# Loop gathers, a shared bank and VectorE's order rearranged in a two-layer hybrid decoder trunk

## Chip, cores and metric

One core of a Trainium2 chip runs the whole program once. The metric is the device time in microseconds, lower is better. All data are f32 except for a few small masks.

## What is computed

The trunk has two identical layers over 256 tokens of width 1024. Each layer has three residual parts:

```
h = h + concat(o_nsa, o_conv, o_hgrn) @ w_out          # token mixing, 1024 wide
h = h + cross_attention(rmsnorm(h), rmsnorm(mem))      # 4 heads into 256 memory tokens
h = h + hier_moe(rmsnorm(h))                           # top-1 group, top-2 of 32 SwiGLU experts
```

Token mixing projects the normalised rows once and splits the columns among sparse attention (8 query heads, 2 key heads; compressed, selected and window branches, each with a softmax, weighted by a sigmoid gate), a short gated convolution, and a gated linear recurrence (HGRN2, 4 heads of 64). Each expert has 1024x1024 gate-and-up weights and 512x1024 down weights, 6.3 MB, and all 32 of a layer are read. The last step is a final RMSNorm.

## The kernel before

Five engines run instruction streams that are written out by hand and tied together by semaphores; the order of each stream is the order of the code. TensorE's block starts at line 512, ScalarE's at 1084, GpSimd's at 1307, VectorE's at 1410, SyncE's (all DMA) at 369. Each block loops over the two layers.

**Banks.** The eight PSUM banks are handed from use to use by the table `USES` (line 44). Entry n of a bank's list may be filled when all entries ahead of it are drained:

```
def bank_free(eng, l, use):
    b, n = PLACE[use]
    eng.wait_ge(drained[b], l * len(USES[b]) + (n + 1))
    return banks[b]
```

So two uses that stand next to each other in one list are serial: the second cannot be filled before an engine has copied out the first.

**Dense stages.** `scores(n)` (line 716) multiplies queries by keys for attention group n, `maxima(n)` and `normalise(n)` on VectorE (1584, 1594) and `exps(n)` on ScalarE (1187) make the softmax, `turn_probs(n)` (739) transposes the probabilities, `keep_pT(n)` copies one half out on ScalarE (1202) and the other on VectorE (1607), and `values(n)` (748) multiplies by the values. NN is 6: groups 0 to 5 are the mixing attention, NN and NN+1 the cross-attention. Between them TensorE does projections (`two_T`, `two_N`: cb, cc, hg, ch, hi) and the levels of the recurrence: `half_level(L)` (622) fills a bank pair, `level_mask` (1560) masks it into an accumulator, `level_q` (1549) steps the decay products. The last level is `off` (836 to 844), two half-banks; ScalarE drains it and `hi` at 1227 to 1231. The `av` product (851) needs both. `hg` goes through a sigmoid in three VectorE instructions, 1702 to 1705. In the cross-attention `turn("y", "cross", tt)` transposes the normalised rows (banks yT0 to yT3), `memory_values(tt)` and `cross_query(tt)` project. ScalarE drains memory values (memv), and only then does exps(NN).

**Expert loop.** The experts are taken in 16 pairs (line 1001), a larger and a smaller one: 64 slots of rows for the larger, 32 for the smaller. `gather(n, b)` (983) multiplies the normalised rows by a one-hot matrix into bank b (0 or 1), eight matmuls; VectorE's `gathered(n, b)` (1830) scales the result into half b of xg. The pair's gate-and-up matmuls run in two halves of the contraction, each with the small-expert group into bank 2 and the larger one's own group into bank 3. Before, gather(t, 1) stands in the middle of the first half and gather(t+1, 0) behind the second. Then come six transposes of the hidden rows, ScalarE's copy of them (1290), the down matmuls (1053 to 1067), VectorE and ScalarE's copies and the scatter back (1072).

Weights come as loads of 2 MB into six slots, a third set of them alternating with the dense buffers. SyncE issues them in a fixed order; each waits for the group of matmuls that frees its slot, the first ones of a pair for

```
ins.then_inc(small_read if half == 0 else efilled[2], 1)
...
ins.then_inc(half_read if half == 0 else efilled[3], 1)
```

Nine loads (ten in layer 1) are issued ahead of the loop while the cross-attention runs; the next is issued when small_read of the first pair is signalled.

Of the kernel before, what the change touches and what calls it, by code (L numbers as in the profile page):

```python
# [81 lines left out]
def hymba(nc, L, x, mem, w_units, w_gu, w_dn, norm_final,  # L82
# [9 lines left out]
    with ctx:  # L92
# [52 lines left out]
        def pcol(l, a, n):  # L145
            return par[:, l, a:a + n]
# [366 lines left out]
        def _(pe):  # L513
# [14 lines left out]
            for l in range(DEPTH):  # L528
# [49 lines left out]
                if l:  # L578
                    for b in (0, 1):
                        pe.wait_ge(edrained_of[l - 1][b], n_pairs + 2 - b)  # L580
                    for b in (2, 3):
                        pe.wait_ge(edrained_of[l - 1][b], n_pairs * 2 + 1)
                    pe.wait_ge(edrained_of[l - 1][7], n_pairs * 2 + 1)
                    pe.wait_ge(ev("memG"), l)
# [218 lines left out]
                scores(1)  # L803
# [9 lines left out]

                turn_probs(0)
# [18 lines left out]
                two_N("hi", dense[:, 1, 2048:4096].rearrange("p (k c) -> p k c", k=8), 0, 256, xnT)  # L833
                values(3)

# [3 lines left out]
                for c in range(2):  # L839
                    for half in range(2):  # L840
                        ch = slice(half * HD, (half + 1) * HD)
                        ins = mm(bks[half][:, c * P:(c + 1) * P], kt[1][ch, c, 0:P], qt[1][ch, c, P:256], True, True)
                        if c == 1:
                            bank_done(ins, f"off_{half}")
                scores(5)
# [4 lines left out]
                settled("off_0", "off_1", "hi")  # L850
# [77 lines left out]
                turn("y", "cross", 1)  # L928
                settled("cq0")
                scores(NN)  # L930
                bank_done(memory_values(1), "memv")
# [65 lines left out]
                gather(0, 0)  # L997
                wait("npass_ready")
                alone(pe)
                npass = pe.value_load(npass_i[0:1, 0:1], min_val=1, max_val=MAXP)  # L1000
                def pair(t, odd, slot_of):
# [3 lines left out]
                    for b in range(2):  # L1005
                        pe.wait_ge(edrained[2 + b], it * 2 + 1)
                    for half in range(2):
                        pe.wait_ge(edrained[half], t + 2)
# [10 lines left out]
                        if half == 0:  # L1019
                            gather(t, 1)  # L1020
# [25 lines left out]
                    ins.then_inc(efilled[6], 1)  # L1046

# [37 lines left out]
        def _(act):  # L1085
# [9 lines left out]
            for l in range(DEPTH):  # L1095
# [131 lines left out]
                bank_drained(drain("hi", [(hi_b, whole, 1.0)]), "hi")  # L1227
                for half in range(2):
                    use = f"off_{half}"
                    ao = A_[2].rearrange("p (c h) t -> p c h t", h=2)[:, :, half, :]  # L1230
                    bank_drained(drain(use, [(ao, lambda b: two(b[:, 0:256]), 1.0)]), use)
                exps(5)
# [178 lines left out]
        def _(dve):  # L1411
# [58 lines left out]
            for l in range(DEPTH):  # L1470
# [211 lines left out]

                normalise(0)
                maxima(1)
                level_mask("lv8", 4)
                level_q(32)
# [13 lines left out]
                normalise(3)  # L1700

# [4 lines left out]
                level_mask("lv64", 7)  # L1706
                maxima(4)
                keep_pT(3)

# [120 lines left out]
                def gathered(n, b):  # L1830
                    dve.wait_ge(efilled[b], n + 1)
                    g = bc(pcol(l, G_FFN + 4 * b, 4).unsqueeze(2), 4, ROWS)
                    V.tensor_tensor(xg[:, 4 * b:4 * b + 4, :], banks[b][:, 0:4 * ROWS].rearrange("p (d s) -> p d s", d=4),  # L1833
                                    g, MUL).then_inc(edrained[b], 1)

                gathered(0, 0)
# [22 lines left out]
                with dve.Fori(0, npass * PAIRS) as t:  # L1859
                    it = t  # L1860

                    gathered(t, 1)
# [12 lines left out]
                    gathered(t + 1, 0)  # L1875
# [129 lines left out]
```

## Time and profile before

| | |
|---|---|
| runs, us | 1367.99, 1371.49, 3233.67 (median 1371.49) |
| profiled execution, us | 1367.99 |
| its span, us | 1364.9 |
| TensorE busy | 1218.5 us, 89% |
| VectorE busy | 483.4 us, 35% |
| ScalarE busy | 246.2 us, 18% |
| HBM read | 453.53 MB, 333 GB/s over the span |

The span is that of the instructions; 3.1 us lie around it. The layers' expert loops run from about 238 to 682 us and from about 910 to 1351 us, the dense stages ahead of each. In rows of the timeline the first two numbers are start and duration in us, and what stands in brackets is the idle time of the engine before the row and what released it; x16 counts records, two for each matmul of f32 data. A matmul's records overlap their neighbours a little, so that the start of the next row is the better end of a group.

### The profile page before, as it was taken

To read this page: it belongs to the slowest core of one execution; us is meant where nothing else is said; L and a number is where in the kernel's file an instruction comes from. 1 tells how busy PE (TensorE), PEld (TensorE's weight loads), DVE (VectorE), ACT (ScalarE), POOL (GpSimd) and SP (SyncE) were. 2 spreads that over 40 slices of the span, in tenths; PEclk is the share of its full clock that TensorE was granted. 3 is DMA by queue.
4 is the path that set the end of the run, shared out by engine and by line. 5 is a ranking of instruction groups with operands and counts; after the bars stand their busy time and mean duration, and the time that the engine had idled before them with its cause. 6 is when DMAs were issued, how large, how long until landed. Compare 5 with 4: busy or idle time off the path is not lost.

```text
span 1364.9 us, 26014 instructions
## 1 busy us (share of the span) xinstructions
PE 1218.5 (89%) x10656; PEld 723.8 (53%) x10656; DVE 483.4 (35%) x1094; ACT 246.2 (18%) x573; POOL 77.5 (6%) x104
## 2 busy tenths in 40 slices
PE   7999997998898888898899999979999899898995
PEld 6978665444443444444488885644434444444442
DVE  4276326332322223222252663362222223222323
ACT  3022223111111111111120222221111111111111
POOL 0221200000000000000031230000000000000000
PEclk9999898999999999999999999979999999899998
DMA  8331348899999999999944113789999999999993
GB/s 360 114 140 62 124 183 372 338 427 429 430 428 427 429 430 429 427 428 429 416 181 151 52 63 124 312 341 428 429 427 428 429 429 428 428 428 429 429 427 158
DMA packets 33267, 455.27 MB, mean 334 GB/s; under 512 B 3776, under 2 KB 4160, under 8 KB 5312
## 3 DMA queue, kind: packets, MB, share of 16 engines
q1 hardware_dynamic: 33216, 454.59, 79.4%
q8 instruction: 31, 0.51, 0.1%
q14 instruction: 20, 0.16, 0.0%
HBM read 453.53 MB, written 1.05 MB: 333 GB/s over the span
## 4 chain that ended last, share of the span: by engine, by line
PE 63%; DMA 27%; DVE 4%; ACT 2%; issue 2%; SPq 1%; DVEq 0%; ACTq 0%
PE bank L515 60%; DMA share<-in_w_dn 24%; DMA streams<-in_w_gu 3%; DVE rest L1882 1%; PE bank L745 1%; SPq L391 1%; PE bank L574 1%; ACT rest L1290 1%; DMA share<-in_mem 0%; PE bank L1041 0%; DVE small L1588 0%; DVE h L1504 0%; ACT streams L1197 0%; ACT ring L1197 0%; ACT rest L1197 0%
## 5 line engine op out<-in xcount | busy, mean ns | idle before, releaser
L515 PE MATMUL bank<-share,rest 128*32 128x512 f32 (+1 forms) x2432 | 272.4, 528 | 51.9 <-DMA share<-in_w_dn 36.9
L515 PE MATMUL bank<-dense,rest 128*32 128x256 f32 (+2 forms) x1824 | 188.9, 476 | 8.4 <-DMA share<-in_w_gu 4.5
L515 PE MATMUL bank<-ring,rest 128*32 128x256 f32 (+1 forms) x1792 | 176.8, 482 | 3.3 <-DVE rest L1833 1.8
L515 PEld LDWEIGHTS bank<-share,rest 128*32 128x32 f32 x2432 | 99.1, 113 | 150.2 <-issue 119.1
L515 PE MATMUL bank<-streams,dense 128*128 128x256 f32 (+2 forms) x928 | 152.9, 339 | 1.8 <-ACT streams L1128 1.8
L515 PE MATMUL bank<-rest 96*128 96x512 f32 (+1 forms) x288 | 122.0, 579 | 34.2 <-DVE rest L1882 34.2
L515 PEld LDWEIGHTS bank<-rest,xhat 128*128 128x128 f32 x1056 | 126.1, 196 | 42.7 <-issue 42.7
L515 PEld LDWEIGHTS bank<-streams,dense 128*128 128x128 f32 (+1 forms) x928 | 132.9, 177 | 17.8 <-issue 3.5
L515 PE MATMUL bank<-rest,xhat 128*128 128x96 f32 x1056 | 137.0, 284 | 2.6 <-DVE rest L1791 2.6
L515 PEld LDWEIGHTS bank<-dense,rest 128*32 128x32 f32 (+1 forms) x1824 | 68.6, 111 | 116.6 <-issue 87.0
L515 PEld LDWEIGHTS bank<-ring,rest 128*32 128x32 f32 x1792 | 62.9, 111 | 106.8 <-issue 83.0
L1890 DVE TENSOR_TENSOR h<-h,bank 128x512 f32<-128x512 f32 x128 | 88.1, 688 | 57.3 <-PE bank L515 57.3
L1833 DVE TENSOR_TENSOR rest<-bank,par 128x384 f32<-128x384 f32 x66 | 36.8, 558 | 190.2 <-PE bank L515 190.2
L515 PEld LDWEIGHTS bank<-rest 96*128 96x128 f32 (+1 forms) x288 | 48.8, 189 | 95.5 <-issue 95.3
L1286 ACT ACTIVATE rest<-bank 64x512 f32<-64x512 f32 x32 | 18.8, 588 | 442.8 <-PE bank L515 442.8
L1873 DVE TENSOR_TENSOR rest<-rest,bank 64x512 f32<-64x512 f32 x64 | 35.7, 558 | 174.3 <-ACT rest L1286 148.0
L1879 DVE COPY rest<-bank 64x512 f32<-64x512 f32 x32 | 22.2, 693 | 178.1 <-PE bank L515 178.1
L515 PE MATMUL bank<-dense,ring 128*32 128x128 f32 (+1 forms) x384 | 63.6, 381 | 0.0
L1292 ACT ACTIVATE rest<-bank 64x512 f32<-64x512 f32 x32 | 18.9, 591 | 167.2 <-PE bank L515 167.2
L515 PEld LDWEIGHTS bank<-dense,ring 128*32 128x32 f32 (+1 forms) x384 | 31.3, 138 | 29.7 <-issue 29.7
L515 PE MATMUL bank<-dense,streams 128*128 128x256 f32 (+2 forms) x256 | 44.6, 332 | 0.0
L1286 ACT ACT_TABLE_LOAD x32 | 41.1, 1283 | 10.0 <-issue 5.0
(238 smaller groups left out, 988.7 us busy)
## 6 DMA issues: line engine op xcount, KB each, us to landing
share<-in_w_dn SPq DMA_DIRECT2D x64, 2048.0 KB, 18.7
ring<-in_w_gu SPq DMA_DIRECT2D x48, 2048.0 KB, 20.8
dense<-in_w_gu SPq DMA_DIRECT2D x48, 2048.0 KB, 23.7
share<-in_w_gu SPq DMA_DIRECT2D x24, 2048.0 KB, 22.0
dense<-in_w_units SPq DMA_DIRECT2D x18, 2048.0 KB, 9.4
streams<-in_w_gu SPq DMA_DIRECT2D x8, 2048.0 KB, 26.9
dense<-in_w_units SPq DMA_DIRECT2D x4, 1024.0 KB, 5.9
dense<-in_w_units SPq DMA_DIRECT2D x2, 1184.0 KB, 5.6
```

Of the source, the lines that this page charges most:

```text
L391: e = sp.value_load(order_i[0:1, bass.ds(pair * 2 + s % 2, 1)], min_val=0, max_val=E - 1)
L515: return pe.matmul(out_ap, lhsT=lhsT, rhs=rhs, start=start, stop=stop, skip_group_check=True)
L574: ins = pe.transpose(bk[:, d * P:(d + 1) * P], rows[:, tt, k * P:(k + 1) * P], ident)
L745: ins = pe.transpose(bk[:, c * P:(c + 1) * P], probs(n)[:, at:at + P], ident)
L1286: act.activation(sgate[UP, 0:512], banks[2][0:HD, 0:512], ACT.Silu).then_inc(edrained[2], 1)
L1290: act.activation(ht_b, banks[6][:, 0:384], ACT.Copy).then_inc(edrained[6], 1)
L1292: act.activation(ys[0:HD, 0:512], banks[4][0:HD, 0:512], ACT.Copy).then_inc(edrained[4], 1)
L1833: V.tensor_tensor(xg[:, 4 * b:4 * b + 4, :], banks[b][:, 0:4 * ROWS].rearrange("p (d s) -> p d s", d=4), g, MUL).then_inc(edrained[b], 1)
L1873: V.tensor_tensor(hid[UP, c0:c1], sgate[UP, c0:c1], banks[b][UP, 0:c1 - c0], MUL).then_inc(edrained[b], 1)
L1879: V.tensor_copy(ys[0:HD, 512:1024], banks[4][UP, 0:512]).then_inc(edrained[4], 1)
L1882: ins = V.tensor_copy(ys[2 * SLOTS:3 * SLOTS, q * 256:(q + 1) * 256], banks[5][q * SLOTS:(q + 1) * SLOTS, 0:256])
L1890: V.tensor_tensor(hh, hh, banks[b][:, 0:512], ADD).then_inc(edrained[b], 1)
```

## The change

Five places of the code are moved; no instruction is added or removed except that a pair of gathers is hoisted ahead of the loop.

1. Expert loop: gather(t, 1) leaves the first half; gather(t+1, 1) stands behind the transposes, gather(0, 1) ahead of the loop. VectorE's gathered takes both halves in one place, and the pair's first matmul waits for both.
2. `off` is filled ahead of `hi`, on TensorE, in bank 1's list and in ScalarE's drains.
3. scores(1) goes behind half_level(8) and the compressed-branch matmuls; VectorE masks lv8 and steps level_q(32) ahead of normalise(0) and maxima(1).
4. VectorE's sigmoid of hg goes behind the mask of lv64, maxima(4) and keep_pT(3).
5. Cross-attention: memory_values(1) goes ahead of scores(NN), and yT2 and yT3 exchange banks.

```diff
 USES = {
-        "wo0", "wo2", "yT0", "cq0", "yT3", "co0", "co2", "zT2"],
-    1: [..., "lv32_1", "lv64_1", "hi", "off_1",
-        "wo1", "wo3", "yT1", "yT2", "cq1", "co1", "co3", "zT3", "pos"],
+        "wo0", "wo2", "yT0", "cq0", "yT2", "co0", "co2", "zT2"],
+    1: [..., "lv32_1", "lv64_1", "off_1", "hi",
+        "wo1", "wo3", "yT1", "yT3", "cq1", "co1", "co3", "zT3", "pos"],
...
                 bank_done(ins, "cmp_t")
-                scores(1)
                 half_level(8)
...
+                scores(1)
                 turn_probs(0)
...
                 turn_probs(3)
-                two_N("hi", dense[:, 1, 2048:4096].rearrange("p (k c) -> p k c", k=8), 0, 256, xnT)
-                values(3)
                 wait("qt128")
                 wait("kt128")
                 bks = [bank_free(pe, l, f"off_{half}") for half in range(2)]
...
+                two_N("hi", dense[:, 1, 2048:4096].rearrange("p (k c) -> p k c", k=8), 0, 256, xnT)
+                values(3)
                 scores(5)
                 turn_probs(4)
                 values(4)
-                settled("off_0", "off_1", "hi")
+                settled("off_0", "hi")
...
                 turn("y", "cross", 1)
+                bank_done(memory_values(1), "memv")
                 settled("cq0")
                 scores(NN)
-                bank_done(memory_values(1), "memv")
                 cross_query(1)
...
                 gather(0, 0)
+                gather(0, 1)
                 wait("npass_ready")
...
                     for b in range(2):
+                        pe.wait_ge(edrained[b], t + 2)
                         pe.wait_ge(edrained[2 + b], it * 2 + 1)
                     for half in range(2):
-                        pe.wait_ge(edrained[half], t + 2)
...
                         ins.then_inc(small_read if half == 0 else efilled[2], 1)
-                        if half == 0:
-                            gather(t, 1)
...
                     ins.then_inc(efilled[6], 1)
+                    gather(t + 1, 1)
```

ScalarE and VectorE:

```diff
                 keep_pT(3)
-                bank_drained(drain("hi", [(hi_b, whole, 1.0)]), "hi")
                 for half in range(2):
                     use = f"off_{half}"
                     ao = A_[2].rearrange("p (c h) t -> p c h t", h=2)[:, :, half, :]
                     bank_drained(drain(use, [(ao, lambda b: two(b[:, 0:256]), 1.0)]), use)
+                bank_drained(drain("hi", [(hi_b, whole, 1.0)]), "hi")
...
+                level_mask("lv8", 4)
+                level_q(32)
                 normalise(0)
                 maxima(1)
-                level_mask("lv8", 4)
-                level_q(32)
                 keep_pT(0)
...
                 normalise(3)
+                level_mask("lv64", 7)
+                maxima(4)
+                keep_pT(3)
 
                 wait_drained(dve, l, "hg")
                 link(V.tensor_scalar(hgs_b, hgs_b, 1.0, None, ADD))
                 link(V.reciprocal(hgs_b, hgs_b))
                 link(V.tensor_tensor(hgs_b, hgs_b, hgr_b, MUL))
-                level_mask("lv64", 7)
-                maxima(4)
-                keep_pT(3)
-
                 normalise(4)
...
-                gathered(0, 0)
+                gathered(0)
...
-                    gathered(t, 1)
                     dve.wait_ge(onehot_ready, t + 1)
...
-                    gathered(t + 1, 0)
+                    gathered(t + 1)
                     dve.wait_ge(efilled[7], it * 2 + 1)
```

On TensorE, behind turn_probs(3) of layer 0 and of layer 1 (L745 are the transposes of probabilities, `dense,streams` x16 is the projection hi, `ring,share` x8 is values(3), `share` 128x128 x4 is off, `share` 128x256 x4 is scores(5)), in brackets the semaphores waited for:

```order
+L515 MATMUL bank<-share 128x128 [waits bank0_drained,bank1_drained,kt,qt]
+L515 MATMUL bank<-share 128x128 x3
 L515 MATMUL bank<-dense,streams 128x256 [waits bank1_drained]
 L515 MATMUL bank<-dense,streams 128x256 x15
 L515 MATMUL bank<-ring,share 64x128 [waits bank5_drained,bank4_drained]
 L515 MATMUL bank<-ring,share 64x128 x7
-L515 MATMUL bank<-share 128x128 [waits bank0_drained,bank1_drained,kt,qt]
-L515 MATMUL bank<-share 128x128 x3
 L515 MATMUL bank<-share 128x256 [waits bank3_drained,bank2_drained]
```

off has moved past hi and values(3); hi's wait for bank 1 to be drained now stands right behind off's filling of it.

On VectorE, in front of the attention's second group (L1568 and L1552/L1557 are the mask lv8 and level_q(32), L1599 and L1603 the start of normalise(0), L1588 maxima(1), L1609 keep_pT(0)):

```order
+L1568 COPY_PREDICATED share<-lvmask,bank 128x4x128 x2
+L1552 TENSOR_TENSOR share<-share 128x512
+L1557 TENSOR_TENSOR share<-share 128x8x32
 L1599 RECIPROCAL small<-small 128x8
 L1603 TENSOR_TENSOR small<-small,gate 128x8
```

The mask and the level step have moved ahead of the scaling that turn_probs(0) waits for.

On TensorE, the entry of the loop in layer 0 (L515 with `rest,xhat` are gathers, L1000/L1001 the read of the number of passes, `ring,rest` 32x512 the first small-expert group, L359 and L1008 are waits):

```order
 L515 MATMUL bank<-rest,xhat 128x96 x7
-L1000 TENSOR_LOAD npass_i [waits npass_ready]
-L1000 ISA x2
+L515 MATMUL bank<-rest,xhat 128x96 [waits ebank1_drained_0]
+L515 MATMUL bank<-rest,xhat 128x96 x7
+L1001 TENSOR_LOAD npass_i [waits npass_ready]
+L1001 ISA x2
 L1078 UNCONDITIONAL_BRANCH
 L1078 ISA
-L1008 REGISTER_ALU [waits ebank3_drained_0,ebank2_drained_0]
-L359 ISA [waits ebank0_drained_0]
+L1008 ISA [waits ebank0_drained_0]
+L359 ISA [waits ebank3_drained_0,ebank1_drained_0,ebank2_drained_0]
```

The second gather now stands in front of the first expert matmul, which waits for banks 0 and 1 both.

## Rows read from the trace of the kernel before

**Rows 1.** Page, part 2: DMA engines' busy tenths in 40 slices.

```profile
DMA  8331348899999999999944113789999999999993
```

**Rows 2.** Windows: stretch, length, busy us; last three: clock, DMA share, GB/s.

```profile
230.00:245.00 15.00, 11.11 (x67) 6.69 (x68) 9.09 (x50) 1.50 (x2) 0.00 (x0) 0.60 0.31 129
...
400.00:500.00 100.00, 90.00 (x850) 42.31 (x852) 26.76 (x53) 12.43 (x22) 0.00 (x0) 0.97 1.01 429
...
240.00:242.00 2.00, 2.00 (x12) 0.45 (x8) 1.66 (x9) 0.00 (x0) 0.00 (x0) 0.53 0.00 0
```

**Rows 3.** Timeline of SyncE's queue: first loads issued inside layer 0's loop.

```profile
244.31 4.16 SPq L388 DMA_DIRECT2D ring<-in_w_gu  x2
```

**Rows 4.** Timeline of TensorE: late in layer 0's loop.

```profile
618.28 5.37 PE L515 MATMUL bank<-share,rest 128*32 128x512 f32 x64 [0.87 <-ACT rest L1290]
...
671.30 2.02 PE L515 MATMUL bank<-rest,xhat 128*128 128x96 f32 x16
...
675.99 5.37 PE L515 MATMUL bank<-share,rest 128*32 128x512 f32 x64 [1.92 <-DMA share<-in_w_dn]
```

**Rows 5.** Timeline of TensorE: the last down group of layer 1.

```profile
1344.38 5.37 PE L515 MATMUL bank<-share,rest 128*32 128x512 f32 x64 [0.97 <-ACT rest L1290]
```

**Rows 6.** Timelines of TensorE and VectorE: entry of layer 0's loop.

```profile
233.29 3.70 PE L515 MATMUL bank<-rest,xhat 128*128 128x96 f32 x16 [1.28 <-DVE rest L1791]
237.91 5.58 PE L515 MATMUL bank<-ring,rest 128*32 128x512 f32 x32 [0.91 <-DVE rest L1833]
...
237.10 0.56 DVE L1833 TENSOR_TENSOR rest<-bank,par 128x384 f32<-128x384 f32 x1 [1.34 <-PE bank L515]
```

**Rows 7.** Timeline of TensorE: scores(NN), memory_values(1), turn_probs(NN).

```profile
198.07 1.13 PE L515 MATMUL bank<-rest 64*128 64x256 f32 x8
199.13 3.72 PE L515 MATMUL bank<-ring 128*128 128x256 f32 x16
...
207.15 1.09 PE L745 MATMUL bank<-cst,rest 128*128 128x128 f32 x8 [0.72 <-DVE rest L1605]
```

**Rows 8.** Timeline of VectorE: maxima and scaling of group NN+1.

```profile
209.33 1.29 DVE L1588 TENSOR_REDUCE small<-bank 128x2 f32<-128x512 f32 x2 [0.36 <-PE bank L515]
...
213.10 1.22 DVE L1605 TENSOR_TENSOR streams<-streams,small 128x1024 f32<-128x1024 f32 x1
```

**Rows 9.** Timelines: TensorE (scores(1), turn_probs(0)), VectorE (lv8, keep_pT(0)).

```profile
98.23 1.16 PE L515 MATMUL bank<-share 64*128 64x128 f32 x16
...
102.80 1.04 PE L745 MATMUL bank<-cst,ring 128*128 128x128 f32 x8
...
101.19 1.35 DVE L1568 COPY_PREDICATED share<-lvmask,bank 128x512 f32<-128x512 uint8 x2
...
103.94 0.69 DVE L1609 COPY ring<-bank 128x512 f32<-128x512 f32 x1
```

**Rows 10.** Timeline of TensorE: the projection hi, and values(4).

```profile
137.41 7.17 PE L515 MATMUL bank<-dense,streams 128*128 128x256 f32 x32
...
151.37 1.09 PE L515 MATMUL bank<-ring,share 128*64 128x128 f32 x16 [3.05 <-ACT ring L1087]
```

**Rows 11.** Timeline of VectorE: the reciprocal of hg, and maxima(4).

```profile
131.17 3.35 DVE L1704 RECIPROCAL share<-share 128x512 f32<-128x512 f32 x1
...
137.25 1.27 DVE L1588 TENSOR_REDUCE small<-bank 128x2 f32<-128x512 f32 x2
```

**Rows 12.** Timeline of ScalarE: keep_pT(3), and the drains of off.

```profile
140.57 0.61 ACT L1087 ACTIVATE ring<-bank 128x512 f32<-128x512 f32 x1
...
146.28 0.66 ACT L1087 ACTIVATE share<-bank 128x256 f32<-128x256 f32 x2 [1.07 <-PE bank L515]
```

**Rows 13.** TensorE: values(5) of layer 0; values(4), values(5) of layer 1.

```profile
164.54 1.09 PE L515 MATMUL bank<-ring,share 128*64 128x128 f32 x16
...
826.74 1.09 PE L515 MATMUL bank<-ring,share 128*64 128x128 f32 x16 [3.04 <-ACT ring L1087]
...
836.62 1.09 PE L515 MATMUL bank<-ring,share 128*64 128x128 f32 x16
```

More of the change, by code:

```diff
@@ L579, in _ @@
                     for b in (0, 1):
-                        pe.wait_ge(edrained_of[l - 1][b], n_pairs + 2 - b)
+                        pe.wait_ge(edrained_of[l - 1][b], n_pairs + 2)
                     for b in (2, 3):
@@ L1829, in _, with gathered @@
                 own("npass_ready", V.tensor_copy(npass_i[0:1, 0:1], r_np[0:1, :]))
[L1830 to L1834, printed above, removed]
-                gathered(0, 0)
+                def gathered(n):
+                    for b in range(2):
+                        dve.wait_ge(efilled[b], n + 1)
+                        g = bc(pcol(l, G_FFN + 4 * b, 4).unsqueeze(2), 4, ROWS)
+                        V.tensor_tensor(xg[:, 4 * b:4 * b + 4, :], banks[b][:, 0:4 * ROWS].rearrange("p (d s) -> p d s", d=4),
+                                        g, MUL).then_inc(edrained[b], 1)
+                gathered(0)
                 wait("route_exp")
```

2 rows, old and new, of the table USES are left out of this document.

## The prediction

> **What bounds the kernel now.** I read the page's DMA line first, then windows over loop and dense stages, SyncE's queue, and last the timelines of TensorE, VectorE and ScalarE at the edited places. Of its 40 slices [rows 1] the ones inside the two expert loops stand at 9, the ones of the dense stages at 1 to 8. So the program has two regimes. In the loop the DMA engines are full: share 1.01, 429 GB/s over 100 us [rows 2]. 96 expert loads of 2.097 MB go into each layer; at 429 GB/s one takes 4.89 us. Ahead of the loop DMA is nearly idle: share 0.31 from 230 to 245 us, because the first nine loads have landed and the tenth waits for the first slot that TensorE gives back. SyncE issues it at 244.31 [rows 3]. The other 87 loads at 4.89 us make 425.3 us; the last has landed when TensorE starts on it at 675.99 [rows 4], 431.7 us after 244.31. The 6 us over the product are start and latency; nothing in between is idle. So a layer lasts as long as: time to the first returned slot, plus about 431 us that TensorE cannot shorten, plus a tail. Edits in the loop body are worth what they do to its first returned slot and its last pair; edits in the dense stages are paid in full wherever TensorE (or what it waits for) is the chain, as in nearly all of them.
>
> **The loop body.** gather(t+1,1), eight matmuls, moves from behind the first half's small-expert matmuls to behind the transposes. One gather takes 2.02 us [rows 4]. In a pair that TensorE bounds it would fill the wait for ScalarE's copy of the hidden rows, 0.87 us (the row at 618.28 in [rows 4]); in a pair that waits for the down weights it fills 1.92 us of a wait (at 675.99 in [rows 4]). Neither makes a load come sooner: I cost the loop at 0. If that cover is gone, 32 pairs give 0.9 us each (a rival below). The gather of the last pair, whose result is thrown away, is free in layer 0 (the transposes end 1.92 us ahead of 675.99, and 2.0 us more make 676.1). In layer 1 the down weights are there already and the wait is for ScalarE, 0.97 us [rows 5]; 2.0 in its place costs +1.0 us. Bounds: 0 to +2.0.
>
> **The entry of the loop.** Now both gathers come before the first expert matmul, and it needs both halves of xg. gather(0,0) takes 3.70 us at 233.29, not 2.02, because the clock is at its lower level, 1.2 GHz, until nearly 242 (0.53 of full speed from 240 to 242 [rows 2, 6]). The second gather ends near 233.29 + 7.36 = 240.65 against 237.0; VectorE's multiply behind it starts at 240.75 and takes 0.56 (the row at 237.10 in [rows 6]), so the first expert matmul starts at about 241.55 and not 237.91. Before, 4.1 us of its group's 5.58 [rows 6] ran at the lower clock, which is 2.05 us of work at full clock, and 1.5 us at full clock: 3.55 in all. From 241.55 only 0.45 us are slow (0.22 of that work), so 0.45 + 3.33 = 3.8 us, and the slot is returned at about 245.35 and not 243.49: +1.9 us a layer. Lower bound 1.2 (the clock is back sooner, since TensorE now has no pause), upper 3.7 (it is back no sooner than behind this group). VectorE's routing chain behind the multiply is late by 3.7 us; its results are wanted only behind the second half of the first pair.
>
> **The cross-attention.** Scores(NN) now stand behind memory_values(1), not ahead of it, and the first transposes of yT now go to bank 0, which ScalarE must empty of cq0. That is 0.4 us on TensorE: yT2 cannot start before ScalarE's copy is over, where before only yT3 was held. Then: memory_values(1) 3.6 us, scores 1.1 us [rows 7], so the scores end at 198.45 + 3.6 + 1.05 = 203.1 instead of 199.2. What used to hold exps(NN) was ScalarE's drain of the memory values, queued ahead of it. Now it is the scores' own chain, whose length I take from the twin group behind it: maxima at 209.33, scaling over at 213.10 + 1.22 = 214.32, 4.99 us [rows 8]. 203.1 + 5.0 = 208.1 instead of 207.15 [rows 7]: +1.0 us a layer; bounds 0 to +1.5.
>
> **Scores(1) and VectorE's order around level 8.** VectorE now masks lv8 and steps level_q(32) ahead of normalise(0). Before, normalise(0) was over long before its probabilities were wanted at 102.80, where TensorE had no idle time [rows 9]. Now VectorE waits for half_level(8), which starts where scores(1) did, at 98.23, and takes the same 1.16 us [rows 9]; mask and level take 103.94 - 101.19 = 2.75 us [rows 9]; normalise 1.65 us (1.22 as in rows 8, and two small ones). With 0.15 for the semaphore that gives 99.4 + 0.15 + 2.75 + 1.65 = 103.95. TensorE's work up to turn_probs(0) is the same as before, so it stands still from 102.8 to 104.0: +1.2 us a layer; bounds 0.8 to 1.6. Exps(1) and keep_pT(0) are late as well, but 7 us of the cc projection cover them.
>
> **hi behind off.** This is the largest term. Both off_1 and hi live in bank 1. Before, hi came first and bank 1 was free at 137.41 [rows 10]. Now off_1 fills it at once (0.55 us: both off banks have half the matmuls of a level's 1.16), and hi waits until ScalarE has drained off_1. ScalarE's order is exps(4), keep_pT(3), off_0, off_1, hi. From VectorE's maxima(4) to ScalarE's keep_pT(3) it takes 140.57 - 137.25 = 3.32 us [rows 11, 12], keep_pT(3) and both off drains (0.61 and 0.66, overlapping a little) 1.2 more [rows 12]. Maxima(4) starts at 136.75 now, half a microsecond earlier: the sigmoid of hg (some 5 us of VectorE, 3.35 of them the reciprocal at 131.17 [rows 11]) has gone from ahead of mask lv64 to behind keep_pT(3). So off_1 is free at about 136.75 + 3.32 + 1.2 = 141.3, and TensorE, through with off at 137.95, stands still for 3.35 us. hi (7.1 us), values(3) and scores(5) follow; all is 3.4 us late. Bounds: 2.5 (ScalarE gets at it sooner) to 3.7. The sigmoid in its new place ends near 144.0 and normalise(4) near 145.7, before turn_probs(4) at 151; its move is worth nothing of itself. Moving hi away from in front of turn_probs(4) removes no stall either: the 3.05 us wait at 151.37 [rows 10] runs from scores(5) over maxima and exps to keep_pT(4), and moves along whole. Unit 10, which waits for hi, is loaded some 10 us before it is used.
>
> **Sum.** A layer: 1.2 + 3.4 + 1.0 + 1.9 = 7.5 us; two layers 15.0, and 1.0 for the tail: 16.0. Then the clock. The same work, from values(4) to values(5), took 164.54 - 151.37 = 13.2 us in layer 0 and 836.62 - 826.74 = 9.9 us in layer 1, each after a wait of 3.0 us [rows 10, 13]: the clock fell to its lower level in one and not in the other, and a fall costs up to 3.3 us. The new wait ahead of hi is 3.35 us, in both layers. By the one fall in two that these rows show I add one fall, +3.3 (none: 0, or -3.3 if the old one goes too; all four waits: +9.9). 1367.99 (the profiled execution: span 1364.9 and 3.1 around it) + 16.0 + 3.3 = 1387.3. The median of the runs shown is 1371.49, 0.3% higher; I predict from the profiled one: 1387, which is 1.4% above it.
>
> The Trainium skill (TensorE: Matmul & The Clock Gate, "HAM oscillation — how this bites in real kernels") describes a kernel whose TensorE stands waiting between bursts, and in which the clock gate throttles again at each of them. Rows 13 agree for one of two. By it every such wait costs its fall, the rival below.
>
> **Rivals.**
> (a) The clock falls at every long wait: 16.0 + 9.9 us, and where the clock also does not return until behind the first expert group, 1.8 us more in each layer: 1367.99 + 29.5 = 1397.5, slower by over 2%. For: the layer-0 fall, and the long stretch at the lower clock ahead of each loop [rows 2, 6]. Against: layer 1's wait without one. It decides from three falls on with the late return.
> (b) The loop is bound by TensorE after all, and 0.9 us a pair is won: 32 x 0.9 = 28.8, less 16.0: 1355, faster than before. For: in pairs like the one at 618.28 [rows 4] the chain runs over ScalarE and not over a load. Against: DMA share 1.01 over stretches that hold such pairs [rows 2]. It wins from 0.5 us a pair on.
> (c) ScalarE or bank 1 is free sooner than I read, and the wait ahead of hi doesn't arise: 16.0 - 6.8 = 9.2, 1377. Against: the bank's list names off_1 just ahead of hi.
>
> **How the numbers follow.** Forecast 0.74; (a) 0.11; (b) 0.04; (c) 0.11. A measurement of this kernel tells some 2% from no change, 27 us. Slower by over 2%: most of (a) and little of the forecast, 0.09; faster by over 2%: below even (b), 0.01; within: 0.90. The range goes from (c) less a little to (a): 1375 to 1398.
>
> **What would show it.** In the changed profile: TensorE's hi projection released by ScalarE's drain of off_1 after over 3 us (wrong if under 1); turn_probs(0) released by VectorE's scaling about 1.2 us late; turn_probs(NN) about 1 us later after the scores' chain; the first returned slot 1.9 us later against gather(0,0); DMA at 429 GB/s all through both loops and the loops as long as before from first returned slot to last load. If the loops are shorter, (b) holds and my account of the bound is wrong.

## The result, and the profile after

The changed kernel takes 1392.38 us (median of 4 runs, 1387.20 to 1393.35), the kernel before 1370.78 beside it: ratio 1.0156, 95% interval [1.0121, 1.0193]. The forecast was 1387 in a range of 1375 to 1398. The profiled execution took 1389.85 us with a span of 1387.8, 22.9 us over that of before; its mean granted clock is 0.960 against 0.970.

The timeline of TensorE after the change, layer 0, at the places that the prediction names (start, duration, and in brackets the idle time ahead of the group with what ended it):

```profile
98.76 0.38 PE L801 MATMUL bank<-cst,ring 128*128 128x128 f32 x2
99.70 1.16 PE L515 MATMUL bank<-share 64*128 64x128 f32 x16 [0.56 <-ACT rest L1087]
...
105.40 1.09 PE L745 MATMUL bank<-cst,ring 128*128 128x128 f32 x8 [0.97 <-DVE ring L1605]
...
139.06 1.04 PE L745 MATMUL bank<-cst,ring 128*128 128x128 f32 x8
140.04 0.71 PE L515 MATMUL bank<-share 64*128 64x128 f32 x8
144.17 8.86 PE L515 MATMUL bank<-dense,streams 128*128 128x256 f32 x32 [3.42 <-ACT share L1087]
...
155.29 1.04 PE L745 MATMUL bank<-cst,ring 128*128 128x128 f32 x8
159.38 1.97 PE L515 MATMUL bank<-ring,share 128*64 128x128 f32 x16 [3.05 <-ACT ring L1087]
...
173.61 1.10 PE L515 MATMUL bank<-ring,share 128*64 128x128 f32 x16
...
206.64 1.07 PE L574 MATMUL bank<-cst,xhat 128*128 128x128 f32 x8 [0.56 <-ACT rest L1087]
...
217.31 1.09 PE L745 MATMUL bank<-cst,rest 128*128 128x128 f32 x8 [1.32 <-DVE rest L1605]
...
243.46 5.51 PE L515 MATMUL bank<-rest,xhat 128*128 128x96 f32 x32 [1.28 <-DVE rest L1790]
249.86 5.75 PE L515 MATMUL bank<-ring,rest 128*32 128x512 f32 x65 [0.90 <-issue]
```

Every row that answers to one of before is read by its start. Turn_probs(0), 102.80 before [rows 9], is at 105.40. Hi, at 137.41 before [rows 10], follows off (140.04) only after 3.42 us of waiting for ScalarE, and takes 8.86 us instead of 7.17. Values(5), 164.54 before [rows 13], is at 173.61: +9.07. Turn_probs(NN), 207.15 before [rows 7], is at 217.31: +10.16. Both gathers together start at 243.46, 10.17 after the 233.29 of [rows 6]. From there to the last pair of layer 0 the distance does not grow, as the timeline of SyncE's queue shows (the first load into a returned slot, in layer 0):

```profile
254.32 2.07 SPq L388 DMA_DIRECT2D ring<-in_w_gu  x2
```

It answers to 244.31 of before [rows 3]: +10.01. So the price is made in the dense stages and carried unchanged through the loop up to its last pair. Windows of the kernel after show the loop as full as in [rows 2], and the clock at the waits (last three columns: granted clock, DMA share, GB/s):

```profile
144.00:148.00 4.00, 3.83 (x10) 3.10 (x11) 3.86 (x5) 0.12 (x1) 3.71 (x4) 0.58 0.00 0
158.00:168.00 10.00, 8.62 (x48) 8.29 (x49) 2.24 (x4) 2.37 (x7) 0.00 (x0) 0.52 0.67 285
...
246.00:248.00 2.00, 2.00 (x15) 2.00 (x15) 0.56 (x1) 0.84 (x1) 0.00 (x0) 0.73 0.01 4
248.00:250.00 2.00, 1.10 (x13) 0.97 (x16) 0.93 (x4) 0.44 (x1) 0.00 (x0) 1.00 0.00 0
400.00:500.00 100.00, 88.44 (x831) 42.47 (x833) 28.95 (x55) 15.35 (x26) 0.00 (x0) 0.97 1.01 428
```

Granted 0.5 is 1.2 GHz, 1.0 is 2.4 GHz. TensorE runs at the lower level through most of the first 4 us of hi and through the stretch behind values(4); ahead of the loop it comes back to the upper level between 246 and 248, before the first expert group starts at 249.86.

ScalarE's timeline shows what stood ahead of off's drain, for which hi waited:

```profile
141.15 0.48 ACT L1197 ACTIVATE ring<-bank,small 128x256 f32<-128x256 f32 x1 [4.60 <-DVE small L1591]
...
142.96 0.61 ACT L1087 ACTIVATE ring<-bank 128x512 f32<-128x512 f32 x1
143.44 0.68 ACT L1087 ACTIVATE share<-bank 128x256 f32<-128x256 f32 x2
```

TensorE was through with off at 140.75. ScalarE began the four exponentials of exps(4) at 141.15, released by VectorE's maxima, then copied for keep_pT(3) at 142.96 and drained both halves of off at 143.44. Hi started at 144.17.

Layer 1 repeats this. From TensorE's timeline after the change:

```profile
830.61 8.86 PE L515 MATMUL bank<-dense,streams 128*128 128x256 f32 x32 [3.41 <-ACT share L1087]
845.82 1.09 PE L515 MATMUL bank<-ring,share 128*64 128x128 f32 x16 [3.05 <-ACT ring L1087]
...
859.00 1.09 PE L515 MATMUL bank<-ring,share 128*64 128x128 f32 x16
...
1365.34 2.02 PE L515 MATMUL bank<-rest,xhat 128*128 128x96 f32 x16
1367.30 5.37 PE L515 MATMUL bank<-share,rest 128*32 128x512 f32 x64
```

From values(4) to values(5) it is 13.18 us now against 9.88 before [rows 13]: a fall of the clock that layer 1 did not have in the profiled execution of before. The last down group is 22.92 us later than in [rows 5], with no wait, right behind the gather whose result is thrown away.

The account, by the differences between equal places of the two timelines, in us:

| term | layer 0 | layer 1 | both |
|---|---|---|---|
| scores(1) and lv8 (the transposes at L801 to turn_probs(0)) | 1.76 | 1.75 | 3.5 |
| hi behind off (turn_probs(3) to turn_probs(4)), less 1.7 of clock | 3.65 | 3.62 | 7.3 |
| cross-attention (first transposes of yT to turn_probs(NN)) | 1.09 | 1.09 | 2.2 |
| loop entry (first gather to first returned slot) | -0.16 | -0.04 | -0.2 |
| last gather of layer 1, exposed | | 1.0 | 1.0 |
| clock: ahead of the first row above, net | 0.8 | | 0.8 |
| clock: during hi (8.86 for 7.17) | 1.7 | 1.7 | 3.4 |
| clock: values(4) to values(5) | 1.06 | 3.30 | 4.4 |
| clock: last pair of the loop | 1.7 | -1.7 | 0 |

The edits come to 13.8 and the clock to 8.6; with 0.5 in small differences that is the 22.9. The table compares one profiled execution of each kernel. The largest clock entry, 3.30 in layer 1, is a fall that is missing in the profile of before and present in nearly every other profile (see the scores(1) experiment), so it belongs to that execution of before more than to the change.

### The profile page after: what moved, and what is told of

Its sections match the earlier page's. It is cut to its first block, busy times and chain, and to the rows that moved or that the text cites. A ratio compares the mean times of both kernels' runs of the same rounds, so it can differ in the third digit from the quotient of the medians.

```text
span 1387.8 us, 26060 instructions
## 1 busy us (share of the span) xinstructions
PE 1228.5 (89%) x10688; PEld 731.5 (53%) x10688; DVE 487.7 (35%) x1096; ACT 246.6 (18%) x573; POOL 77.4 (6%) x104
## 4 chain that ended last, share of the span: by engine, by line
PE 56%; DMA 34%; DVE 5%; ACT 2%; issue 2%; SPq 1%; DVEq 0%; ACTq 0%
PE bank L515 53%; DMA share<-in_w_dn 17%; DMA share<-in_w_gu 14%; DMA streams<-in_w_gu 3%; PE bank L745 1%; SPq L391 1%; DVE small L1588 1%; DVE rest L1881 1%; PE bank L574 1%; ACT ring L1197 1%; DMA share<-in_mem 0%; PE bank L1040 0%; DVE h L1504 0%; ACT streams L1197 0%; ACT rest L1197 0%
## 5 line engine op out<-in xcount | busy, mean ns | idle before, releaser
L515 PE MATMUL bank<-share,rest 128*32 128x512 f32 (+1 forms) x2432 | 280.1, 533 | 31.2 <-DMA share<-in_w_dn 31.2
L515 PE MATMUL bank<-dense,rest 128*32 128x256 f32 (+2 forms) x1824 | 188.5, 479 | 13.5 <-DMA share<-in_w_gu 9.3
L515 PE MATMUL bank<-ring,rest 128*32 128x256 f32 (+1 forms) x1792 | 175.9, 479 | 19.3 <-DMA share<-in_w_gu 17.5
L515 PEld LDWEIGHTS bank<-share,rest 128*32 128x32 f32 x2432 | 92.0, 114 | 134.9 <-issue 93.6
L515 PE MATMUL bank<-streams,dense 128*128 128x256 f32 (+2 forms) x928 | 154.1, 341 | 1.8 <-ACT streams L1128 1.8
L515 PE MATMUL bank<-rest 96*128 96x512 f32 (+1 forms) x288 | 122.0, 579 | 34.4 <-DVE rest L1881 34.4
L515 PEld LDWEIGHTS bank<-streams,dense 128*128 128x128 f32 (+1 forms) x928 | 133.4, 177 | 18.6 <-issue 4.1
L515 PE MATMUL bank<-rest,xhat 128*128 128x96 f32 x1088 | 140.9, 284 | 2.6 <-DVE rest L1790 2.6
L515 PEld LDWEIGHTS bank<-dense,rest 128*32 128x32 f32 (+1 forms) x1824 | 70.8, 112 | 132.2 <-issue 101.1
L515 PEld LDWEIGHTS bank<-rest,xhat 128*128 128x128 f32 x1088 | 130.1, 196 | 18.1 <-issue 16.0
L515 PEld LDWEIGHTS bank<-ring,rest 128*32 128x32 f32 x1792 | 66.6, 111 | 131.0 <-issue 97.0
L515 PEld LDWEIGHTS bank<-rest 96*128 96x128 f32 (+1 forms) x288 | 48.7, 189 | 95.9 <-issue 95.8
L515 PE MATMUL bank<-dense,ring 128*32 128x128 f32 (+1 forms) x384 | 64.1, 383 | 0.0
L515 PE MATMUL bank<-dense,streams 128*128 128x256 f32 (+2 forms) x256 | 47.9, 348 | 6.8 <-ACT share L1087 6.8
L515 PEld LDWEIGHTS bank<-dense,streams 128*128 128x128 f32 x256 | 42.3, 200 | 11.6 <-ACT share L1087 7.2
L515 PEld LDWEIGHTS bank<-dense,ring 128*32 128x32 f32 (+1 forms) x384 | 31.6, 139 | 30.0 <-issue 30.0
```

What stands on the lines that cost most here:

```text
L515: return pe.matmul(out_ap, lhsT=lhsT, rhs=rhs, start=start, stop=stop, skip_group_check=True)
```

## The experiments

Every time below has runs of the kernel before beside it on its own chip (medians 1369.67 to 1371.64), so that a difference between two changed kernels from different chips can be off by up to 2 us. The first five cut the change into parts.

**The change without hi's part.** The bank list, TensorE's and ScalarE's order of hi and off are as before; all else is changed.

> The change with its second part undone: hi ahead of off again on TensorE, in bank 1 and on ScalarE; everything else as changed. Theory (bank 1 makes hi wait for ScalarE's drain of off_1, and the clock falls at that wait): the two waits of 3.4 us go, and with them one fall each of 1.7 us, so about 10 us under the changed kernel: 1380 (1376 to 1383). Rival (the loop gathers or the late scores cost most of it): no more than 3 us under, 1389. Clock rival (the falls are chance and not tied to the wait): 6.8 us under, 1385.

Measured: 1380.31 us (1379.74 to 1381.45, 4 runs), ratio 1.0073 [1.0057, 1.0090]. Hi follows at 139.49 us without a wait. Hi's part in the whole change is 1392.4 - 1380.3 = 12.1 us, not the 6.8 of the sum. Part 4 of the change, the sigmoid's move, was never run alone; it is in this kernel, and from turn_probs(0) to turn_probs(4) that takes 44.32 us in both layers against 44.48 and 44.49 before, so it is worth 0.2 us at most at its place.

**Hi's part alone.**

```diff
-                two_N("hi", ...)
-                values(3)
                 (both off banks)
+                two_N("hi", ...)
+                values(3)
-                bank_drained(drain("hi", [(hi_b, whole, 1.0)]), "hi")
                 (drains of off_0, off_1)
+                bank_drained(drain("hi", [(hi_b, whole, 1.0)]), "hi")
```

> The kernel before with the second part of the change alone (off ahead of hi). Theory: 2 x 3.4 us of waiting plus up to 1.7 us of clock in each layer, and up to 3.3 more in layer 1 where the later wait may now cost a fall: 7 to 14 us over before, 1378 to 1385, hi released by ScalarE after 3.4 us. Rival (the loop): within 2 us of before.

Measured: 1385.29 us (1383.94 to 1386.88, 4 runs), ratio 1.0110 [1.0092, 1.0128]. TensorE's timeline, layer 0:

```profile
137.26 1.04 PE L745 MATMUL bank<-cst,ring 128*128 128x128 f32 x8
...
142.65 9.82 PE L515 MATMUL bank<-dense,streams 128*128 128x256 f32 x32 [3.57 <-ACT share L1087]
...
154.73 1.04 PE L745 MATMUL bank<-cst,ring 128*128 128x128 f32 x8
```

That is 14.7 us over the kernel before, just above the expected 7 to 14. The wait is the predicted one, but from turn_probs(3) to turn_probs(4) it takes 17.47 us for 10.88 before: 3.6 for the wait, 2.65 for hi at the lower clock. With the 12.1 us above, hi is the largest part by either measure.

**The gathers alone** (both ahead of the first expert group, in the loop behind the transposes).

```diff
                 gather(0, 0)
+                gather(0, 1)
...
-                        if half == 0:
-                            gather(t, 1)
...
+                    gather(t + 1, 1)
```

> The kernel before with the first part alone (both gathers ahead of the loop and behind the transposes). My prediction's step: first returned slot 1.9 us later in each layer, last pair of layer 1 1.0 us longer: 4.8 us over before. What the changed trace suggests instead: first slot as early as before, because the clock comes back during the second gather: 1 to 3 us over before, with first slot within 0.3 us of before counted from the first gather. Rival (the loop is bound by TensorE and the filled wait is won): 10 us or more under before.

Measured: 1370.79 us (1369.82 to 1376.61, 10 runs), ratio 1.0008 [0.9992, 1.0025]: no difference, and at most 3.4 us more. The rival of 0.9 us a pair is out, and so is the predicted cost of 4.8 us. The 1.0 us of the last gather in layer 1 is too small to be told from nothing here. Windows of this kernel, and then of the kernel before, over the same 4 us at the loop's entry:

```profile
236.00:238.00 2.00, 2.00 (x12) 2.00 (x11) 0.56 (x1) 1.08 (x1) 0.00 (x0) 0.50 0.02 4
238.00:240.00 2.00, 1.30 (x11) 1.13 (x10) 0.63 (x3) 0.20 (x1) 0.00 (x0) 0.99 0.00 0
```

```profile
236.00:238.00 2.00, 1.09 (x9) 0.88 (x12) 0.83 (x4) 1.00 (x1) 0.00 (x0) 0.50 0.02 4
238.00:240.00 2.00, 2.00 (x12) 0.56 (x16) 1.73 (x9) 0.28 (x1) 0.00 (x0) 0.50 0.00 0
```

With the gathers back to back TensorE works without a pause from 233.22, and the clock is up at 238; before, it stood 0.91 us between gather and first group [rows 6], and the clock was up only near 242. The first returned slot comes at 244.66 for 244.31, 0.4 us later counted from the first gather, a little more than the 0.3 expected. What the second gather costs, the earlier return of the clock gives back all but that. The other profiles bear it out, with two layers in each of 12 kernels. Where two gathers stand back to back the granted clock is up again 3.6 to 4.8 us after the first one's start in nine cases and after 6.8 in one, always ahead of the first group. Where one gather and the pause stand there it is up after 7.5 to 10.5 us in all 14. From the first gather to the first returned slot it takes 11.3 us in the mean of the ten and 11.05 in the mean of the 14.

**Scores(1) and lv8 alone.**

```diff
-                scores(1)
                 half_level(8)
...
+                scores(1)
                 turn_probs(0)
...
+                level_mask("lv8", 4)
+                level_q(32)
                 normalise(0)
                 maxima(1)
-                level_mask("lv8", 4)
-                level_q(32)
```

> The kernel before with the third part alone (scores(1) behind half_level(8); VectorE masks lv8 ahead of normalise(0)). Theory: turn_probs(0) waits about 1 us for VectorE's scaling, half_level(8) 0.6 us for ScalarE's drain of cb, which shares bank 1 with it: 1.75 us a layer, 3.5 us over before, 1374. Rival (the shift is absorbed by the later waits, which are at fixed distances from other engines' work): within 0.7 us of before.

Measured: 1377.81 us (1376.44 to 1379.33, 4 runs), ratio 1.0061 [1.0041, 1.0081]: 8.1 us where 3.5 stand in the sum. TensorE's timeline, layer 0:

```profile
98.72 1.16 PE L515 MATMUL bank<-share 64*128 64x128 f32 x16 [0.56 <-ACT rest L1087]
...
104.43 1.09 PE L745 MATMUL bank<-cst,ring 128*128 128x128 f32 x8 [0.97 <-DVE ring L1605]
...
153.06 1.97 PE L515 MATMUL bank<-ring,share 128*64 128x128 f32 x16 [3.05 <-ACT ring L1087]
```

At its place the edit costs 1.75 us in each layer, as in the whole change. Much of the rest is clock far behind it: the window from 156 to 160, behind values(4), whose wait is the same 3.05 us as before, reads

```profile
156.00:160.00 4.00, 4.00 (x21) 4.00 (x21) 0.00 (x0) 0.00 (x0) 0.00 (x0) 0.50 0.48 201
```

and from values(4) to the first transposes of yT it takes 38.5 us in layer 0 and 38.6 in layer 1, against 37.0 and 33.7 in the profiled execution of before.

Layer 1 of that execution of before is the exception. In layer 1 of the kernel with the gathers alone, values(4) and values(5) are 13.15 us apart, as in layer 0, and not 9.88:

```profile
827.24 1.09 PE L515 MATMUL bank<-ring,share 128*64 128x128 f32 x16 [3.04 <-ACT ring L1087]
...
840.39 1.09 PE L515 MATMUL bank<-ring,share 128*64 128x128 f32 x16
```

Nine of the profiled kernels have this wait of 3.04 or 3.05 us, in two layers each. It was followed by the lower clock in 17 of the 18 cases; the only one without is layer 1 of before. The price has two sizes. From values(4) to the first transposes of yT it takes 33.7 us without a fall. It takes 37.0 us in seven cases, in which values(4) itself still runs in 1.09 or 1.10 us, and 38.1 to 38.6 in ten, in which values(4) is slow already (1.33 to 1.98 us). The kernel with the gathers alone, whose time equals that of before, has 37.0 in both layers; against it 3.1 of the 4.6 us that scores(1) costs beyond its place lie here. What decides between the two sizes was not found, nor where the other 1.5 us are.

**Cross-attention alone.**

```diff
-        "wo0", "wo2", "yT0", "cq0", "yT3", ...
+        "wo0", "wo2", "yT0", "cq0", "yT2", ...
...
+                bank_done(memory_values(1), "memv")
                 settled("cq0")
                 scores(NN)
-                bank_done(memory_values(1), "memv")
```

> The kernel before with the fifth part alone (memory_values(1) ahead of scores(NN), banks of yT2 and yT3 exchanged). Theory: 1.1 us a layer, 2.2 us over before, 1373; transposes wait 0.56 us for ScalarE's drain of cq0, turn_probs(NN) 1.3 us for the scores' chain. Rival (it costs nothing alone): within 0.5 us.

Measured: 1374.58 us (1369.45 to 1377.99, 5 runs), ratio 1.0035 [1.0010, 1.0060]. In the trace it is 1.09 us a layer, as expected. The 2.7 us beyond these 2.2 are not explained: five runs that spread over 8.5 us leave them uncertain, and the fall behind values(4) in layer 1 is there in the kernel with the gathers alone too, whose time equals that of before.

The four parts that were run alone cost 0.2, 14.7, 8.1 and 4.9 us, some 28 together, and the whole change 21.6. At its place each part costs about what it costs there in the whole change; what the parts cost in clock does not add up.

**Hi's part, with ScalarE's order mended.** This asks whether hi's price is its place or ScalarE's queue.

```diff
-                exps(4)
-                keep_pT(3)
                 for half in range(2):
...
                     bank_drained(drain(use, ...), use)
+                exps(4)
+                keep_pT(3)
                 bank_drained(drain("hi", [(hi_b, whole, 1.0)]), "hi")
```

> The second part alone, as in the run before it, but ScalarE drains off_0 and off_1 ahead of exps(4) and keep_pT(3). Nothing else differs and hi still follows off_1 in bank 1. Theory (the wait is ScalarE's queue, and the falls of the clock hang on its length): hi waits under 1 us instead of 3.57, runs in 7.2 us at full clock, and the kernel is 2 us or less over before: 1371 to 1374, 12 us under the run with the second part alone. Rival (sharing the bank itself, or hi's late place ahead of turn_probs(4), costs the time): 1382 or more.

Measured: 1374.98 us (1373.77 to 1375.45, 5 runs), ratio 1.0038 [1.0024, 1.0052]: 10.3 us under the kernel with hi's part alone, and 5.3 over the kernel before, where the theory had 2 or less. TensorE's timeline, layer 0:

```profile
138.93 7.17 PE L515 MATMUL bank<-dense,streams 128*128 128x256 f32 x32 [0.71 <-ACT share L1087]
```

The wait is 0.71 us, and hi has its 7.17 us back. So it is the four exponentials and the copy ahead of the drain in ScalarE's queue that make the price, with bank 1 as the tie; hi's place behind off as such costs 1.07 us a layer. The other 3.2 us over before were not traced to one place; in layer 0 the fall behind values(4) is of the larger size (38.6 us).

**The same in the whole change.**

> The changed kernel with one line moved: ScalarE drains off ahead of the exponentials of probabilities 4, not behind them. On the kernel with hi's part of the change alone this took 10.3 us off (1385.3 to 1375.0). Theory (hi's price is ScalarE's order of work, not the position of hi or off as such): 1392.4 - 10.3 = about 1382 us, 1380 to 1385, near the change without hi's part (1380.3); hi waits under 1 us and runs its keys in 7.2 us at full clock in both layers. Rival (in the whole change the clock has other places to fall, so the gain is given back): 1388 us or more with hi's wait gone all the same.

Measured: 1381.33 us (1372.81 to 1385.42, 8 runs), ratio 1.0067 [1.0041, 1.0093]: 11.1 us under the change, as the theory has it. The wait is 0.74 us and hi takes 7.17 in both layers.

**The wait at values(4), filled.** Its 3.05 us stood in the kernel before as well. Four of the six k-steps of wo's first group go ahead of values(4).

```diff
+                (waits for the operands and for bank 0)
+                for k in range(4):
+                    mm(banks[0][:, 0:512], mixT[:, k, 0:P], ..., k == 0, False)
                 values(4)
...
-                out_proj("wo0", 0, 6, 7, mixT, 0, w_mix(0))
+                out_proj("wo0", 4, 6, 7, mixT, 0, w_mix(0))
```

> The kernel before, with the first four of the eight k-steps of the output projection wo0 moved ahead of values(4), where TensorE waits 3.05 us for ScalarE in both layers; the result is unchanged. Theory (dense stages are paid in full, and a long wait also costs the clock): 3.05 us less in each layer and the fall of 3.3 us in layer 0 gone: 6 to 9.5 us under before, 1361 to 1365. Rival (the loads bound these stages too, or the wait only moves to values(5)): within 2 us of before.

Measured: 1367.47 us (1364.02 to 1372.05, 10 runs), ratio 0.9978 [0.9962, 0.9995]: 3.1 us under before, where 6 to 9.5 were expected. Five of the ten runs took 1364.0 to 1365.6 us at a mean granted clock of 0.970 to 0.972, the other five, the profiled one among them, 1369.4 to 1372.1 at 0.965 to 0.969. In the profiled one the wait came back one group on:

```profile
162.25 1.98 PE L515 MATMUL bank<-ring,share 128*64 128x128 f32 x16 [3.24 <-DVE ring L1611]
```

Now values(5) waits for VectorE's copy of its probabilities, which stood behind another wait in VectorE's queue. Behind it the clock falls again in both layers: 0.61 is granted from 162 to 170, and 0.79 from 839 to 847 in layer 1.

**Both filled.** On top of it, VectorE's copy for values(5) goes ahead of its wait for the squares of o, and four k-steps of wo's second group go in behind values(5).

> The kernel with four k-steps of wo0 ahead of values(4), and now also VectorE's keep_pT(5) ahead of the wait for the squares of the recurrence's output, and four k-steps of wo1 between values(5) and the transposes of hgrn_o. The result is unchanged. In the first such run the 3.05 us wait moved to values(5), 3.24 us, behind VectorE's keep_pT(5). Theory: that wait goes without a new one, 3 us a layer and with them falls of the clock of up to 3.3 us: 1359 to 1364. Rival (the wait moves on to the transposes of hgrn_o or to wo0's last steps): 1366 to 1368, as before this step.

Measured: 1359.22 us (1356.02 to 1359.49, 4 runs), ratio 0.9924 [0.9907, 0.9942]: 10.5 us under the kernel before, the fastest of all. TensorE's timeline from turn_probs(4) to the first transposes of yT, in layer 0 of the kernel before and then of this one:

```profile
147.28 1.04 PE L745 MATMUL bank<-cst,ring 128*128 128x128 f32 x8
...
188.38 0.60 PE L574 MATMUL bank<-cst,xhat 128*128 128x128 f32 x4
```

```profile
146.82 1.04 PE L745 MATMUL bank<-cst,ring 128*128 128x128 f32 x8
147.70 3.60 PE L515 MATMUL bank<-dense,ring 128*128 128x512 f32 x8
151.23 1.09 PE L515 MATMUL bank<-ring,share 128*64 128x128 f32 x16
152.25 2.89 PE L515 MATMUL bank<-share 128*128 128x64 f32 x24
...
181.56 0.60 PE L574 MATMUL bank<-cst,xhat 128*128 128x128 f32 x4
```

41.10 us become 34.74, with no wait and the 24 matmuls of the row at 152.25 in 2.89 us where a fallen clock makes them 5.38. Of the 6.4 us the wait is 3.05; the other 3.3 were clock. In layer 1, where the profile of before has the wait and no fall, 37.80 become 34.74: the wait alone.

**The same on the whole change.**

> The changed kernel with the edits of e8_wo_fill2 on top: four k-steps of wo's first group ahead of values(4), VectorE's eviction of the keys of 5 ahead of its wait for the squares, and four k-steps of wo's second group between values(5) and the hot part. The changed kernel ran at 1392.4 us; these edits took 10.5 us off the kernel before (1369.7 to 1359.2). Theory (the waits stand one behind the other on TensorE, so what one edit takes off and another puts on simply add): 1392.4 - 10.5 = about 1382 us, 1379 to 1385; in the trace the wait of 3.05 us at values(4) and that at values(5) are gone, hi still waits about 3.4 us and its projection of keys still takes 8.9 us instead of 7.2 because the granted clock falls there. Rival (the costs share one cause, the clock, so that with hi's wait and its fall left in place the clock falls further down as well and the fill brings little): 1389 us or more, with the fall of half a layer's attention (granted clock near 0.5 around the values of 5) still there in both layers.

Measured: 1375.90 us (1374.51 to 1378.02, 5 runs), ratio 1.0046 [1.0027, 1.0065]. That is 16.5 us under the change, more than the 10.5 expected. The same stretch takes 34.74 us here too, in both layers, against 42.16 and 41.11 in the change: 13.8 saved there by the profiles, where the kernel before saved 9.4, because the changed kernel's profile pays the fall in both layers and the one of before in one. So the costs do not simply add, as the theory had it. Hi keeps its wait and its lower clock (3.40 and 8.61 us in layer 0), and no fall comes behind it, so the rival is out as well.

## Why the prediction was right in direction and range, and where its steps failed

**The loop is set by DMA: right.** From the first returned slot to TensorE's start on the last pair's second gate-and-up half it is 421.70 us before (244.31 to 666.01) and 421.94 after (254.32 to 676.26), at 429 and 428 GB/s; in layer 1 it is 417.11 and 417.28. And the gathers alone change nothing. Rival (b) is refuted.

**The entry of the loop, +1.9 a layer: the step that failed.** It measured -0.16 and -0.04, outside its own bounds of 1.2 to 3.7. The step took the clock's return near 242 as a fixed moment, with the longer gather running into it. The runs showed that the return moves with TensorE's own pause: gathers back to back without a stop brought it back before the first group, 4 to 5 us earlier here, and ahead of the first group in all ten cases of the profiles. The prediction had put "the clock is back sooner" at its lower bound and valued it at 0.7 us; it was worth 2.0.

**Scores(1), +1.2 a layer: mis-sized, 1.75.** The VectorE chain was right: 4.55 us predicted from the end of half_level(8) to turn_probs(0), 4.54 measured (100.86 to 105.40). Left out was the 0.56 us wait ahead of half_level(8). Its second half writes bank 1, from which ScalarE must first have drained cb; scores(1) used to cover that drain.

**Cross-attention, +1.0: right**, 1.09, with both signs it named (yT2 held by ScalarE for 0.56 us, probabilities by VectorE's scaling for 1.32).

**Hi behind off: the wait right, its whole price not.** 3.35 us were predicted and 3.42 and 3.41 came. What came with it is the lower clock during hi itself, 1.7 us in each layer; the sum had put the clock at one of two waits only. The part alone and the part taken out give 14.7 and 12.1 us, the waits 6.8. Rival (c) is refuted: the wait arose in every kernel with ScalarE's old order.

**The tail, +1.0: right**, with the gather at 1365.34 in the place of a wait of 0.97 us. It shows in the timeline only; in runs it is within the noise.

**The clock: +3.3 predicted, 8.6 measured.** Reading rows 13 as "one fall in two" took one execution for the frequency: over all profiles it was 17 of 18. It also set out from an execution of before that had escaped one fall, and 3.3 of the 8.6 are that fall. In the changed kernel all four waits, at hi and at values(4), were followed by the lower level, as rival (a) had it; its late return of the clock, behind the first expert group, was wrong. Rival (a)'s first half, 9.9, is nearer to what the four waits cost (3.4 + 4.4) than the forecast's 3.3. The changed kernel's median is 5.4 us above the forecast of 1387, 2.8 of them because the forecast set out from 1367.99 and not from the median of before. That it came as near is in part luck: the 3.8 us of a cost that did not exist covered part of 5.3 of clock.

The Trainium skill (TensorE: Matmul & The Clock Gate, "HAM oscillation — how this bites in real kernels") has the gate throttle again at each wait between bursts. In the changed kernel the trace agrees, 4 of 4 at 3.05 to 3.42 us; in the kernel before it agrees for one of two at 3.05 us [rows 13]. Over all profiles it agrees for the six waits at hi of 3.39 to 3.57 us and for 17 of the 18 at values(4). Filling the waits removed the falls in both layers in both kernels that did so. That the falls cause the 3.3 us behind a wait is shown by the fill; why one wait of 3.04 us was not followed by a fall when 17 like it were, and why the falls have two sizes, stays open.

## What to carry to other kernels

When work is moved behind another use of the same PSUM bank, read the draining engine's queue from its front: the price is what stands ahead of the drain, and moving the drain up gave 10 to 11 us back here. Look also for what the moved work used to cover, such as the drain of cb. And where TensorE sets the pace, count a wait of about 3 us on it as the wait plus the clock, here 3.3 to 4.9 us behind a wait of 3.05; independent matmuls put into it pay twice, but check where the wait reappears, as it did at values(5) with 3.24 us.

## What was unexpected of the hardware

The length of the wait alone does not say whether the clock falls. In the last pairs of the loop a wait of 2.17 us ahead of 1333.66 in the kernel before was followed by a granted clock of 0.52, and one of 2.34 us ahead of 1357.36 in the changed kernel by 1.00. Windows right behind each, kernel before and then after:

```profile
1334.00:1337.00 3.00, 3.00 (x20) 1.00 (x16) 0.00 (x0) 0.00 (x0) 0.00 (x0) 0.52 1.00 426
```

```profile
1358.00:1361.00 3.00, 3.00 (x32) 1.10 (x28) 0.00 (x0) 0.00 (x0) 0.00 (x0) 1.00 1.00 426
```

And an edit can cost clock in a place far from its own: the scores(1) part alone cost 3.5 us where it stands and 4.6 elsewhere, though the wait at values(4) was as long as before. The profile that one reads first can be the odd one: here it had the only wait of 18 that cost no clock.
